# A two-layer decoder trunk: layer 0's out-projection in plain fp32, and ScalarE's gate moved behind a cast in the small experts

**Profiler page.** One profiled execution on the slowest core, in us unless ns is written; L12 is line 12 of the kernel. 1 busy time (PEld: TensorE's weight loads), 2 busy tenths in 40 slices (PEclk: granted clock), 3 DMA queues, 4 the chain that ended last, 5 costly groups with the idle time before them and its releaser, 6 DMA issues.

```text
span 1262.1 us, 15916 instructions
## 1 busy us (share of the span) xinstructions
PE 1160.2 (92%) x5656; PEld 923.3 (73%) x5656; DVE 936.2 (74%) x1134; ACT 729.3 (58%) x853; POOL 49.5 (4%) x68
## 2 busy tenths in 40 slices
PE   6987999999898978999999999999899899899894
PEld 5955778888797646788788788788677677677673
DVE  4567654555445356888988988898998998998995
ACT  3356344344224325676767776677677777777671
POOL 0036000000004000000000000000000000000000
PEclk9988999999999977999999999999999999999998
DMA  9560345555533133598797797977989999899880
GB/s 352 171 234 35 121 186 225 224 222 234 199 134 134 42 127 133 199 401 325 302 428 307 333 385 305 408 320 305 428 349 392 404 378 390 356 428 386 360 363 35
DMA packets 43950, 348.95 MB, mean 276 GB/s; under 512 B 5264, under 2 KB 11760, under 8 KB 18416
## 3 DMA queue, kind: packets, MB, share of 16 engines
q1 hardware_dynamic: 38592, 334.93, 65.5%
q10 hardware_dynamic: 5296, 13.24, 2.9%
HBM read 347.08 MB, written 1.07 MB: 276 GB/s over the span
## 4 chain that ended last, share of the span: by engine, by line
PE 70%; DVE 14%; ACT 8%; issue 5%; DMA 2%; DVEq 0%; ACTq 0%; POOL 0%; SPq 0%
PE ps L1657 15%; PE ps L1659 15%; PE ps L1658 15%; DVE gu_lo L1053 7%; PE ps L1638 6%; ACT moe_up_hi L666 4%; PE ps L1894 3%; PE ps L1895 3%; DMA dn<-in_l_exp_down 2%; PE ps L2077 2%; ACT W L704 2%; DVE W L1543 1%; PE ps L1904 1%; PE ps L2102 1%; PE ps L1907 1%
## 5 line engine op out<-in xcount | busy, mean ns | idle before, releaser
L1053 DVE TENSOR_TENSOR gu_lo<-gu,moe_up_hi 128x2048 fp32r<-128x2048 f32 x176 | 402.9, 2290 | 49.1 <-ACT moe_up_hi L666 48.0
L666 ACT CAST moe_up_hi<-gu 128x2048 fp32r<-128x2048 f32 x176 | 337.0, 1916 | 0.1
L1053 DVE TENSOR_TENSOR dn_lo<-dn,moe_dn_hi 128x2048 fp32r<-128x2048 f32 (+1 forms) x87 | 176.1, 2024 | 8.4 <-ACT moe_dn_hi L666 6.9
L1894 PE MATMUL ps<-moe_up_hi,xg_hi 128*128 128x512 f32 x352 | 151.4, 430 | 24.0 <-DVE gu_lo L1053 24.0
L666 ACT CAST moe_dn_hi<-dn 128x2048 fp32r<-128x2048 f32 (+1 forms) x87 | 148.8, 1710 | 9.6 <-PE ps L1659 7.3
L1657 PE MATMUL ps<-moe_up_hi,xg_hi 128*128 128x512 f32 x352 | 140.6, 399 | 11.0 <-DVE gu_lo L1053 8.7
L1659 PE MATMUL ps<-moe_up_hi,xg_lo 128*128 128x512 f32 x352 | 138.8, 394 | 0.0
L1658 PE MATMUL ps<-gu_lo,xg_hi 128*128 128x512 f32 x352 | 138.6, 394 | 0.0
L1895 PE MATMUL ps<-gu_lo,xg_hi 128*128 128x512 f32 x352 | 137.9, 392 | 0.0
L666 ACT CAST hT_hi<-ps 128x256 fp32r<-128x256 f32 x66 | 24.7, 374 | 186.8 <-PE ps L2068 100.6
L1894 PEld LDWEIGHTS ps<-moe_up_hi,xg_hi 128*128 128x128 f32 x352 | 66.1, 188 | 61.4 <-DVE gu_lo L1053 42.6
(11 more groups left out here) (280 smaller groups left out, 2030.0 us busy)
## 6 DMA issues: line engine op xcount, KB each, us to landing
gu<-in_l_exp_gate_up SPq DMA_DIRECT2D x88, 2048.0 KB, 12.0
dn<-in_l_exp_down SPq DMA_DIRECT2D x88, 1024.0 KB, 12.0
gu<-in_l_ffn_gate_up SPq DMA_DIRECT2D x11, 2048.0 KB, 9.3
dn<-in_l_ffn_down SPq DMA_DIRECT2D x11, 1024.0 KB, 4.8
W<-in_l_w_out ACTq DMA_DIRECT2D x2, 4096.0 KB, 13.5
W<-in_l_w_in SPq DMA_DIRECT2D x4, 1608.0 KB, 13.2
W<-in_l_w_cols SPq DMA_DIRECT2D x5, 1024.0 KB, 13.0
gu<-in_l_cmpk_w SPq DMA_DIRECT2D x1, 2048.0 KB, 18.4
```

The source lines that it names most:

```text
L666: return nc.scalar.copy(dst, src)
L1053: return v.tensor_tensor(dst, src, hi.bitcast(F32), ALU.subtract)
L1894: mm(dst, x_both(k), high[h][:, k % 4 * HALF:(k % 4 + 1) * HALF], start=(k == 0), stop=False)
```

**Old kernel.**

- median of 3 runs: 1268.19 us (1263.88 to 1269.35)
- profiled execution: 1263.83 us, span 1262.1 us, granted clock 0.969
- TensorE / VectorE / ScalarE / GpSimd busy: 92% / 74% / 58% / 4%
- chain that ended last: PE 70%, DVE 14%, ACT 8%, issue 5%, DMA 2%
- hi cast of half an up piece, ScalarE: 1916 ns, 176 times
- lo remainder of half an up piece, VectorE: 2290 ns, 176 times
- lo remainder of a small expert's down piece, VectorE: 1.75 us
- w_out: hi cast on ScalarE / lo on GpSimd / lo on VectorE: 1.05 / 2.35 / 1.22 us for each k
- first tile's layer norm: statistics start at 137.04 us, transposes of its result at 141.49 us
- second tile's layer norm: statistics start at 148.85 us
- small experts: the same cast comes at 956.76, 1045.79 and 1134.79 us: 89.0 us for one expert

**Computes.**

```python
# layer 0
mix = jnp.concatenate([out_a, out_b], axis=-1)            # (256, 1024)
x = layer_norm(ALPHA * x + mix @ w_out, ln1_g, ln1_b)
x = layer_norm(ALPHA * x + swiglu(x, ffn_gate, ffn_up, ffn_down), ln2_g, ln2_b)

# layer 1, the mixture
for e in range(N_EXPERTS):
    y = y + combine[:, e:e + 1] * swiglu(xt, w_gate[e], w_up[e], w_down[e])   # (1024 -> 2816 -> 1024)
```

**Patch.** Layer 0's out-projection takes the fp32 `w_out` and an fp32 `xT` that ScalarE copies out of bank 6, one plain fp32 product for each k step. The hi and lo parts of w_out (ScalarE, GpSimd, VectorE) and the lo part of the mix (VectorE) are gone with their semaphores. In the small experts the gate of chunk q-1 (ScalarE's Silu, and VectorE's product, cast and remainder) comes after the second half of up piece q+1 in the order of both engines; for big experts' chunks it stays where it was.

```diff
@@ GpSimd, attention of layer 0
-                if 4 <= i < 4 + WO_P:
-                    k = i - 4
-                    pool.wait_ge(wo_hi_made, k + 1)
-                    nc.gpsimd.tensor_tensor(w_out_lo[:, k, :], w_out[:, k, :], w_out_hi[:, k, :].bitcast(F32),
-                                            ALU.subtract).then_inc(wo_lo_p, 1)
@@ ScalarE, attention of layer 0
-            def mix_hi0(i):
+            def mix_turn0(i):
...
-                copy(xTh[:, chunks, tok], ps[6][:, 0:S].rearrange("p (j q) -> p j q", j=2)).then_inc(mix_hi_made, 1)
+                copy(xT[:, chunks, tok], ps[6][:, 0:S].rearrange("p (j q) -> p j q", j=2)).then_inc(mix_turned, 1)
...
-                if 4 <= i < 4 + KD:
-
-                    if i == 4:
-                        act.wait_ge(ld_wout, 16)
-                    copy(w_out_hi[:, i - 4, :], w_out[:, i - 4, :]).then_inc(wo_hi_made, 1)
@@ ScalarE, expert
                     if more:
                         moe_hi_up(e, q + 1, 0)
-                    if up or q == NC:
-                        (moe_silu2_step if small[q - 1] else moe_hT_step)(e, q - 1)
+                    if (up or q == NC) and not small[q - 1]:
+                        moe_hT_step(e, q - 1)
                     if q == NC - 3 and not last:
                         take_rows(e + 1)
                     if q == NC - 1 and not last:
                         (take_xg2 if next_small else take_xg)(e + 1)
                     if more:
                         moe_hi_up(e, q + 1, 1)
+                    if (up or q == NC) and small[q - 1]:
+                        moe_silu2_step(e, q - 1)
                     if up:
                         (moe_raw_step if small[q] else moe_silu_step)(e, q)
@@ VectorE, attention of layer 0
-            def mix_lo0(i):
-
-                chunks, tok = group_place(i)
-                dve.wait_ge(mix_hi_made, group_of(i) + 1)
-                low(mixT_lo[:, chunks, tok], ps[6][:, 0:S].rearrange("p (j q) -> p j q", j=2), xTh[:, chunks, tok])\
-                    .then_inc(mix_lo_made, 1)
...
-                if 5 + WO_P <= i < 5 + KD:
-                    k = i - 5
-                    dve.wait_ge(wo_hi_made, k + 1)
-                    low(w_out_lo[:, k, :], w_out[:, k, :], w_out_hi[:, k, :]).then_inc(wo_lo_v, 1)
@@ VectorE, expert
-                    if up or q == NC:
-                        (moe_hT2_step if small[q - 1] else moe_hTl_step)(e, q - 1)
+                    if (up or q == NC) and not small[q - 1]:
+                        moe_hTl_step(e, q - 1)
...
                     if more:
                         moe_lo_up(e, q + 1, 1)
+                    if (up or q == NC) and small[q - 1]:
+                        moe_hT2_step(e, q - 1)
@@ TensorE, values and out-projection of layer 0
                 if group_of(i) and kind != "W":
-                    pe.wait_ge(mix_lo_made, group_of(i))
+                    pe.wait_ge(mix_turned, group_of(i))
...
-                pe.wait_ge(mix_lo_made, 8 if tt else 6)
+                pe.wait_ge(mix_turned, 8 if tt else 6)
+                pe.wait_ge(ld_wout, 16)
...
                 for k in range(first, first + n):
-                    if tt == 0 and half == 0:
-                        pe.wait_ge(wo_lo_p if k < WO_P else wo_lo_v, k % WO_P + 1)
-                    last = three(ps[OUT0_BANK[2 * tt + half]][:, :], xTh[:, k, tok], mixT_lo[:, k, tok],
-                                 w_out_hi[:, k, cols], w_out_lo[:, k, cols], k == 0, k == KD - 1)
+                    last = mm(ps[OUT0_BANK[2 * tt + half]][:, :], xT[:, k, tok], w_out[:, k, cols],
+                              start=(k == 0), stop=(k == KD - 1))
```

More of the change, by code:

```diff
@@ L264, in build @@
         x0_lo = part("x0_lo", "gu0", 0, KD * S)[:, :].rearrange("p (k s) -> p k s", k=KD)
-        w_out_hi = part("w_out_hi", "gu2", 0, KD * D)[:, :].rearrange("p (k c) -> p k c", c=D)
-        w_out_lo = part("w_out_lo", "W", 0, KD * D)[:, :].rearrange("p (k c) -> p k c", c=D)
-        mixT_lo = part("mixT_lo", "dn1", 0, KD * S)[:, :].rearrange("p (k s) -> p k s", k=KD)
         w_in1 = W[:, 0:KD * W1_COLS].rearrange("p (k c) -> p k c", c=W1_COLS)
@@ L314, in build @@
         blk_made, cmp_pe, cmp_v, cmp_a = sem("blk_made"), sem("cmp_pe"), sem("cmp_v"), sem("cmp_a")
-        mix_hi_made, mix_lo_made = sem("mix_hi_made"), sem("mix_lo_made")
-        wo_hi_made, wo_lo_p, wo_lo_v = sem("wo_hi_made"), sem("wo_lo_p"), sem("wo_lo_v")
+        mix_turned = sem("mix_turned")
         gates_exp, gates_made = sem("gates_exp"), sem("gates_made")
@@ L383, in build @@
         N0, TURN, SUM = len(units0), 3, 4
-        WO_P = KD // 2
         def group_of(i):
@@ L780, in _ @@
                 if i >= SUM and closes_group(i - SUM):
-                    mix_hi0(i - SUM)
+                    mix_turn0(i - SUM)
                 if i == 2:
@@ L1291, in _ @@
                     lo_up(0, ffn_up_hi[i - N0 - 2], i - N0 - 2, ffn_up_part(0, i - N0 - 2))
-                if i >= SUM and closes_group(i - SUM):
-                    mix_lo0(i - SUM)
                 if i in CMP_AT:
                     cmp_step(CMP_AT[i])
-                if 5 + WO_P <= i < 5 + KD:
-                    k = i - 5
-                    dve.wait_ge(wo_hi_made, k + 1)
-                    low(w_out_lo[:, k, :], w_out[:, k, :], w_out_hi[:, k, :]).then_inc(wo_lo_v, 1)
             def out_add(sems, need, tt, banks=(4, 5, 6, 7)):
@@ L1868, in _ @@
                 if i >= N0:
-                    out_proj0(0, (i - N0) // 2, (i - N0) % 2 * WO_P, WO_P)
+                    out_proj0(0, (i - N0) // 2, (i - N0) % 2 * KD // 2, KD // 2)
             out_proj0(1, 0, 0, KD)
```

**Estimate beforehand.** TensorE was taken to bound layer 0's out-projection, and a loop through gate and cast the small experts, with VectorE and DMA close behind. From 1268 us, 8 us for each part gave 1252 us, range 1241 to 1261.

**Outcome.** Run time stayed within half a per cent, down by 0.45%.

| | median | fastest to slowest | ratio to before, 95% interval |
|---|---|---|---|
| before | 1268.04 us | 1263.74 to 1269.39 (20 executions) | |
| after | 1261.91 us | 1255.34 to 1267.54 (20 executions) | 0.9955 [0.9944, 0.9967] |

The change makes the kernel 5.7 us faster (0.45% of 1268, interval 4.2 to 7.1 us), where 16 us and a range of 1241 to 1261 us had been forecast. The profiled execution of the kernel after has a span of 1257.5 us (before 1262.1).

A forecast was written before the change was run, and what follows sets the result against it.

The forecast's parts named there:

- 8 from the out-projection and the casts ahead of it: Layer 0's out-projection and attention before it: 6.2 us from products plus 2 us from casts and remainders, about 8 us.
- 8 from the small experts: Small experts: opening the chunk loop would save 13 us over 44 chunks, counted as 8 us for a close second limit.
- the delayed gate free: Small experts: moving the gate later should cost nothing, because its product is wanted one chunk later.
- a loop of turn, gate, cast, remainder and product: Small experts: 1.0, 0.4, 1.92, 2.29 and 1.8 us add up to about 7.4 us a chunk; gate behind cast opens it.
- VectorE's own 7.1 us as the next limit: Small experts, loop opened: VectorE's work sets 7.1 us a chunk, saving 0.3 us for 44 chunks, 13 us.
- The 5 us taken off for a second limit: Small experts: VectorE busy 91.91% and DMA engines 92%, so 8 us counted instead of 13 us.
- the price of a plain product: Layer 0's out-projection: one plain fp32 product takes 0.43 us against 0.69 us for three fp32r products per k.
- 24 steps of gain at 0.26 us: Layer 0's out-projection: 24 of 32 k steps on the path save 0.26 us each, 6.2 us.
- The casts ahead: Attention before layer 0's out-projection: dropped w_out casts, remainders and mix remainders, few on the chain, give 2 us.
- The prediction's way to a slower kernel: TensorE granted 1.2 GHz ahead of 118 us, plain products 0.86 us each, kernel near 1276 us; chance of slower 0.03.

**Why the prediction was wrong.**

The prediction was faster by 16 us: 8 from the out-projection and the casts ahead of it, 8 from the small experts. The measured gain is 5.7 us, with a ratio of 0.9955 [0.9944, 0.9967]. The direction held; two steps failed, one in each half. The new order alone gave 1.8 us and the out-projection alone 3.2 us, of 8 us each.

**Main cause: in the small experts the late gate of an expert's last chunk gives back what the new order gains.** The prediction called the delayed gate free, since its product is wanted one chunk later. That holds for ten chunks of eleven. For the last one TensorE puts the down products at the head of its next iteration, ahead of the up products, and everything that ends the expert follows from them: the cast of its result, the remainder, the scatter. In the kernel after, VectorE makes both remainders of the next up piece first (4.49 us from 1059.38) and the last gate only at 1063.78 us; TensorE waits 2.61 us for it, ScalarE then 7.53 us and VectorE 4.85 us. From one expert's chunk 1 to the next expert's chunk 0, measured at the copy of the raw products that ScalarE makes once a chunk, the time falls from 79.98 to 74.71 us, a gain of 5.3; the one step from that chunk 0 to chunk 1 rises from 9.05 to 14.23 us, a loss of 5.2. So the distance of two experts stays at 88.94 us (before 89.03). The new order without the new out-projection had a ratio of 0.9986 [0.9977, 0.9995]. With the last chunk's gate alone put back in its old place there, the distance fell to 85.17 us and the kernel was 17.6 us faster than before (0.9861 [0.9837, 0.9884]).

**What set the pace was read rightly; what came of it agrees in the sum alone.** The prediction had a loop of turn, gate, cast, remainder and product that holds a chunk at 7.4 us, then VectorE's own 7.1 us as the next limit: 0.3 us for 44 chunks, 13 us. With the loop opened and the last gate early, the small experts, from the first raw copy of 44 to the last, went from 345.5 us to 332.9 us, 12.6 us less. But the plain chunks fell from 7.44 to 6.81 us, twice the forecast, and what limits them there is TensorE, busy for 13.61 of 13.61 us over two chunks, with VectorE at 13.34; four of an expert's eleven steps carry other work and gained nothing, and the one across its end lost 0.7 us. That the sum came near 13 is luck in part.

**The 5 us taken off for a second limit** were put down to VectorE and the transfers by their busy shares. With down pieces of 256 KB in place of 1024 KB and the old order, the ratio was 0.9993 [0.9976, 1.001]: no limit there at a share of 0.92 to 0.94. With the new order the middle experts kept their distance too (88.79 us at a share of 0.76), but the small experts as a whole went from 344.1 to 338.8 us and the ratio from 0.9955 to 0.9924. So full transfers cost some 5 us in the new order, nearly all in the first and the last expert; in the last, ScalarE waits 1.6 us for each down piece and a chunk takes 7.38 us in place of 6.81. With the last gate early that expert's chunks still take 7.4 us, and the 12.6 us are what is left after it. How fast that kernel would be with light transfers was not tried.

**The second failed step: the price of a plain product.** It was taken as 0.43 us, the distance of two weight loads in layer 1's out-projection. But the profile lists one plain product of 512 columns as two rows. The page's counts show it: 96 fp32r products went, 32 plain ones came, and the instructions fell by 32, not by 64. A k step therefore costs 0.86 us, against 0.69 us for three fp32r products, and 24 steps of gain at 0.26 us were in truth 32 steps of loss at 0.17 us: 5.5 us more instead of 6.2 us less (an estimate from these distances). With only the products exchanged and all casts kept, the stretch from the attention's first exponential to the dense part's first gate grew from 86.85 to 92.33 us, by 5.5 us; that whole kernel was 1.8 us slower (1.0014 [1.0003, 1.0025]). The rows would have told it before: the small experts' single fp32 down product in the source stands in the timeline of the kernel before as a group of two.

```profile
1013.43 1.02 PE L1904 MATMUL ps<-dn,hT_hi 128*128 128x512 f32 x2
```

The Trainium skill, in "FP8 and Floating Point Precision", section "TensorE Precision Notes", says that true FP32 takes four passes through the array. The trace agrees in size: 0.86 us is 3.7 times the 0.23 us of one fp32r product (0.69 us for three).

**The casts ahead were worth about what was said, a little more.** Without them the same stretch was 3.3 us shorter than with them at nearly the same granted clock (0.86 against 0.88); 2 us had been forecast. So the out-projection's part is a loss of 2.1 us in that stretch (88.98 against 86.85 us; 3.0 against two other traces of the old code, 86.02 and 86.03 us). Still the out-projection alone made the kernel 3.2 us faster (0.9975 [0.9956, 0.9995]), with a median that did not move (1267.88 against 1267.82 us). What turns it is seen in the records of the clock but was not isolated: its twelve executions fall into a group of five at about 1260 us with clocks of 0.973 or more and one of seven at about 1268 us with 0.968 or 0.969, and in the profiled execution of the kernel after the clock is 1.00 from 90 to 118 us where before it was 0.88. That stretch then took 84.78 us, 4.2 us less than the same code took at 0.86. Which condition picks the group stays open, and so does why the 5.5 us of the exchanged products came to only 1.8 us in that kernel's median; the one profiled execution of the kernel before is among its fastest (1263.83 against a median of 1268), and a single pair of traces cannot settle some 4 us.

**The prediction's way to a slower kernel** was that TensorE would be granted 1.2 GHz ahead of 118 us and the plain products would take 0.86 us for that reason. They take 0.86 us at a granted clock of 1.00: the number came by another way. The clock from 90 to 118 us hardly fell either: it was 0.86, 0.87 and 1.00 in three traces with the new out-projection, 0.88 before.

**What to carry to other kernels.**

A step that is moved back is free only if its result is late in every place where it is read: look at the first and the last turn of the loop as well as at the middle, since there the consumer's order is often another. Before a product's price is taken from the distance of rows, count the rows against the products in the source. A high share of the DMA engines is no limit by itself: with a quarter less to move, the middle experts kept their pace, while the last expert's chunks fell from 7.38 to 6.81 us. The waits that end with a transfer tell more than the share, read expert by expert. A sum that comes out right can hide two errors; compare the pieces that were added up.

**What was not expected of the hardware.**

- TensorE's stop for the late gate costs more than its length. After 3 us with 0.39 us of work, the granted clock is 0.57 on average over the next 4 us, and the two rows of the fp32 down product take 1.91 us instead of 1.02. The kernel before has a clock of 1.00 from 900 to 1165 us; the two full kernels with the late last gate have 0.98, the one with it early has 1.00 again. The Trainium skill says in "TensorE: Matmul & The Clock Gate", section "What's actually happening", that the throttled clock is the default and that activity lifts it; the trace agrees in that the clock falls behind the stop and comes back under work.
- The same out-projection code ran its stretch in 88.98 us in one execution, 88.86 us in a second and 84.78 us in a third, at granted clocks of 0.86, 0.87 and 1.00 between 90 and 118 us. Differences of a few us between two single traces of this kernel are of that size.
